# Even and odd lag sums, an on-chip decay table, and 35 unread products in the opening stage of a diffusion backbone

**Profiler page.** One profiled execution on the slowest core, in us unless ns is written; L12 is line 12 of the kernel. 1 busy time (PEld: TensorE's weight loads), 2 busy tenths in 40 slices (PEclk: granted clock), 3 DMA queues, 4 the chain that ended last, 5 costly groups with the idle time before them and its releaser, 6 DMA issues.

```text
span 1425.3 us, 18359 instructions
## 1 busy us (share of the span) xinstructions
PE 1394.5 (98%) x7256; PEld 1131.4 (79%) x7256; DVE 1040.4 (73%) x1251; ACT 568.5 (40%) x828; POOL 366.5 (26%) x341
## 2 busy tenths in 40 slices
PE   5999999999999999999999999999999999999998
PEld 1335888888888788888888888889888878899987
DVE  4294999999999878789888845556645677677554
ACT  2554223222222333444333412214435666666432
POOL 1000543443443021112111333443100155432000
PEclk9999999999999999999999999999999999999999
DMA  9998547455555574446465866651424442333674
GB/s 345 412 371 345 185 148 236 158 183 164 191 174 157 158 234 147 160 126 199 156 215 180 320 232 215 221 195 64 163 89 152 145 148 91 117 103 106 219 257 144
DMA packets 62214, 271.73 MB, mean 191 GB/s; under 512 B 6624, under 2 KB 12720, under 8 KB 42288
## 3 DMA queue, kind: packets, MB, share of 16 engines
q1 hardware_dynamic: 41952, 192.93, 38.6%
q0 software_dynamic: 20176, 77.61, 17.1%
HBM read 256.62 MB, written 13.90 MB: 190 GB/s over the span
## 4 chain that ended last, share of the span: by engine, by line
PE 86%; DVE 6%; DMA 4%; ACT 2%; issue 2%; POOL 1%; ACTq 0%; DVEq 0%; POOLq 0%
PE banks L1212 17%; PE banks L1213 17%; PE banks L1216 17%; DMA ada_ring<-in_ada_first 2%; PE banks L2432 2%; PE banks L2433 2%; PE banks L2438 2%; PE banks L2182 2%; PE banks L2185 2%; PE banks L2179 2%; PE banks L1410 2%; PE banks L2457 2%; DVE wl L1160 1%; DMA hybias<-in_hy_bias 1%; PE banks L582 1%
## 5 line engine op out<-in xcount | busy, mean ns | idle before, releaser
L1212 PE MATMUL banks<-xh,wh 128*128 128x512 f32 (+1 forms) x1264 | 459.3, 372 | 0.0
L1213 PE MATMUL banks<-xl,wh 128*128 128x512 f32 (+1 forms) x1264 | 454.8, 368 | 0.0
L1160 DVE TENSOR_TENSOR wl<-raw,wh 128x2048 fp32r<-128x2048 f32 (+1 forms) x125 | 285.1, 2281 | 99.9 <-ACT wh L1154 99.8
L1154 ACT ACTIVATE wh<-raw 128x2048 fp32r<-128x2048 f32 (+1 forms) x125 | 236.7, 1894 | 229.0 <-PE banks L1216 126.4
L1212 PEld LDWEIGHTS banks<-xh,wh 128*128 128x128 f32 x1264 | 238.2, 188 | 45.0 <-issue 5.7
L1216 PE MATMUL banks<-xh,wl 128*128 128x512 f32 (+1 forms) x1264 | 272.1, 368 | 0.0
L1213 PEld LDWEIGHTS banks<-xl,wh 128*128 128x128 f32 x1264 | 238.3, 189 | 38.9 <-issue 0.2
L1216 PEld LDWEIGHTS banks<-xh,wl 128*128 128x128 f32 x1264 | 221.1, 189 | 39.3
L440 POOL DMA_DIRECT2D ada_w<-in_ada_rest x128 | 70.0, 547 | 473.7 <-DVE ada_acc L429 310.4
L417 DVE SCALAR_TENSOR_TENSOR ada_acc<-ada_w,cond,ada_acc 128x1024 f32<-128x1024 f32 x120 | 167.9, 1399 | 4.4 <-DMA ada_w<-in_ada_rest 2.2
L429 DVE SCALAR_TENSOR_TENSOR ada_acc<-ada_w,cond,ada_acc 128x1024 f32<-128x1024 f32 x90 | 131.5, 1461 | 0.0
(11 more groups left out here) (406 smaller groups left out, 2161.9 us busy)
## 6 DMA issues: line engine op xcount, KB each, us to landing
ada_w<-in_ada_rest POOLq DMA_DIRECT2D x128, 512.0 KB, 4.2
raw<-in_ev_tiles SPq DMA_DIRECT2D x52, 1024.0 KB, 6.5
ada_ring<-in_ada_first SPq DMA_DIRECT2D x32, 1024.0 KB, 12.9
raw<-in_out_tiles SPq DMA_DIRECT2D x16, 1024.0 KB, 5.9
raw<-in_od_wide SPq DMA_DIRECT2D x16, 1024.0 KB, 4.9
raw<-in_od_gates SPq DMA_DIRECT2D x16, 1024.0 KB, 4.9
raw<-in_out_wide SPq DMA_DIRECT2D x16, 1024.0 KB, 5.7
hT<-in_hT POOLq DMA_DIRECT2D x4, 1024.0 KB, 11.9
```

The source lines that it names most:

```text
L1154: nc.scalar.activation(b.wh[:, t % 2, 0:width], b.raw[:, t % 2, 0:width], ACT.Copy).then_inc(s.hi_done, 1)
L1160: nc.vector.tensor_tensor(b.wl[:, t % 2, 0:width], b.raw[:, t % 2, 0:width], b.wh[:, t % 2, 0:width].bitcast(F32), ALU.subtract).then_inc( ...
L1212: nc.tensor.matmul(out, wh[:, k, :], b.xh[:, seg, k, :], start=(k == 0), stop=False)
L1213: nc.tensor.matmul(out, wh[:, k, :], b.xl[:, seg, k, :], start=False, stop=False)
```

**Timings so far.**

| what | us |
|---|---|
| time of the kernel, median of three | 1430.98 |
| lowest, highest | 1427.83, 1431.26 |
| the profiled execution's own time | 1427.1 |
| its span in the trace | 1425.3 |
| TensorE busy (share of the span) | 1394.5 (98%) |
| VectorE busy | 1040.4 (73%) |
| ScalarE busy | 568.5 (40%) |
| moved by DMA | 271.73 MB, 191 GB/s |
| granted TensorE clock | 1.0 of full speed |

**Computes.**

```python
sh_l, sc_l, g_l = jnp.split((jax.nn.silu(c) @ ada_w[i] + ada_b[i])[:, None, :], 3, axis=-1)
sh_c, sc_c, g_c = jnp.split(jax.nn.silu(c_ctx) @ ada_w[i] + ada_b[i], 3, axis=-1)
u_lat = _rmsnorm(h_lat, norm_g[i]) * (1.0 + sc_l) + sh_l
...
def _hyena_filters(L, w1, b1, f1, w2, b2, f2, w3):
    ...
    h = jnp.sin(f1.astype(F32) * (z @ w1.astype(F32) + b1.astype(F32)))
    h = jnp.sin(f2.astype(F32) * (h @ w2.astype(F32) + b2.astype(F32)))
    h = (h @ w3.astype(F32)).reshape(L, HYENA_ORDER, 2, B_WIDTH)
    deltas = jnp.linspace(DECAY_MAX, DECAY_MIN, B_WIDTH, dtype=F32)
    return h * jnp.exp(-t[:, None] * deltas[None, :])[:, None, None, :]

def _long_conv(u, h):
    L = u.shape[1]
    k = jnp.concatenate([h[:, 0], jnp.zeros_like(h[:1, 0]), h[:0:-1, 1]], axis=0)
    k = k / jnp.sum(jnp.abs(k), axis=0, keepdims=True)
    uf = jnp.fft.rfft(u.astype(F32), n=2 * L, axis=1)
    kf = jnp.fft.rfft(k, n=2 * L, axis=0)
```

**Change tried.**

- The 256 lags are ordered even first, odd second. The spectra need sums over even and over odd lags for half of the frequencies only; the other half are the sum's mirror. So each of the two spectra takes two products with one bank each in place of four, and VectorE adds and subtracts the two (`join_lags`), ScalarE copying the odd one out first.
- The decay table is made on the chip: two products spread a row, and four exponentials of ScalarE make the table. Its 1 MB load goes, and the lag table is half as large.
- The absolute sums are accumulated in 128 columns by 16 narrow products in place of four wide ones; one transpose in place of four. The tap is made from the kept sums by four small products of VectorE.
- The first small loads (identity, rows, small weights, the decay row) go alone: GpSimd's queue issues its loads only when they have landed. The filter weights come in two loads in place of four, and the bias in four small loads at the start in place of one in each group.
- The norm's spread row is kept in SBUF. GpSimd takes the scaling of eight of the sixteen hT tiles and twelve of the low parts from VectorE. The filter ticks and the shift ticks are moved.
- TensorE's queue gets 35 products of `ident` and 512 columns of `core` into bank 0, which nothing reads: behind pieces 0 to 8, in the numbers 4, 6, 4, 3, 3, 3, 3, 6, 3.

```diff
+    parity = np.concatenate([np.arange(0, L, 2), np.arange(1, L, 2)])
+    mirrored = np.concatenate([theta[:, :P], theta[:, :P - 1:-1]], axis=1)
...
-FILTER_TICK = (1, 6, 11, 16)
-STAGE_TICK = (0, 2, 3, 4)
+FILTER_TICKS = ((2, 3, 4, 5), (6, 8, 9, 10), (11, 13, 14, 15), (16, 18, 19, 20))
+AFTER_STORE = {1: [("low", 0), ("low", 1), ("low", 2), ("low", 3)],
+               2: [("low", 4), ("low", 5), ("scale", 8), ("scale", 9), ("low", 6), ("low", 7), ("scale", 10), ("scale", 11)],
+               3: [("scale", 12), ("scale", 13), ("scale", 14), ("scale", 15)] + [("low", k) for k in range(8, 12)]}
 SQUARE_TICK = 7
-SPLIT_HIGH = {20: 0, 26: 1}
+UNREAD = {0: 4, 1: 6, 2: 4, 3: 3, 4: 3, 5: 3, 6: 3, 7: 6, 8: 3}
+SPLIT_HIGH = {21: 0, 26: 1}
-SHIFT_TICK = {14: 0, 19: 1, 25: 2}
+SHIFT_TICK = {14: (0, 1), 15: (2, 3), 16: (4, 5), 18: (6, 7), 25: (8, 9, 10, 11)}
-SCALE_TICK = {11: (0, 1), 12: (2, 3), 13: (4, 5), 15: (6, 7), 17: (8, 9), 18: (10, 11), 20: (12, 13), 21: (14, 15)}
+SCALE_TICK = {11: (0, 1), 12: (2, 3), 13: (4, 5), 15: (6, 7)}
...
     @blk.gpsimd
     def _(pool):
+        pool.wait_ge(s.rows_in, 64)
         for o in range(2):
-            for side in range(2):
-                pool.dma_start(b.w3[o][64 * side:64 * side + 64, :],
-                               g.hy_w3[0, :, 2048 * o + BW * side:2048 * o + BW * side + BW]).then_inc(s.flt_in, 16)
-        pool.dma_start(b.decay[:], g.decay.rearrange("p (a c) -> p a c", a=2)).then_inc(s.flt_in, 16)
...
+            pool.dma_start(b.w3[o][:], g.w3[o]).then_inc(s.flt_in, 16)
+
+        bias = g.hy_bias.rearrange("a o (c j n) -> j a (o c) n", c=2, j=4)
+        for j in range(4):
+            pool.dma_start(b.hybias[32 * j:32 * j + 1], bias[j]).then_inc(s.flt_in, 16)
...
                 pe.wait_ge(s.flt_sd, 3 * f + 2)
-                for m in (1, 3):
-                    for h in range(2):
-                        last = nc.tensor.matmul(ps[2 + m // 2], b.lag[:, h, m * P:(m + 1) * P], b.flt_d[:, h, :],
-                                                start=(h == 0), stop=(h == 1))
-                    last.then_inc(s.k_mm, 1)
+                for odd in range(2):
+                    nc.tensor.matmul(ps[2 + odd], b.lag[:, odd, P:2 * P], b.flt_d[:, odd, :], start=True,
+                                     stop=True).then_inc(s.k_mm, 1)
...
             ada_matmuls(tick)
             if tick == 0:
-                pe.wait_ge(s.curved, 2)
+                pe.wait_ge(s.curved, 6)
                 nc.tensor.matmul(ps[3][0:64, 0:256], b.w2, b.mlp3[:], start=True, stop=True).then_inc(s.mlp_mm, 1)
             if tick % 4 == 0 and tick > 0:
                 ada_turn(tick // 4 - 1)
+            for _ in range(UNREAD.get(tick, 0)):
+                nc.tensor.matmul(ps[0], b.ident, b.core[:, 0:4 * P], start=True, stop=True)
...
+        for c in range(2):
+            act.wait_ge(s.colsT, 2 + c)
+            for odd in range(2):
+                a.activation(b.decay[:, odd, 512 * c:512 * c + 512], ps[4 + c], ACT.Exp,
+                             scale=b.cols[:, 278 + odd:279 + odd]).then_inc(s.curved, 1)
...
+        def join_lags(f, cosine):
+
+            even, odd = ps[2 + 2 * cosine], b.kstage[:, f % 2, 3 - cosine, :]
+            dve.wait_ge(s.odd_lags, 2 * f + cosine + 1)
+            v.tensor_tensor(b.kstage[:, f % 2, 1 - cosine, :], even, odd, ALU.add).then_inc(s.k_scaled, 1)
+            dve.wait_ge(s.k_scaled, 4 * f + 2 * cosine + 1)
+            parts = (even, odd) if cosine else (odd, even)
+            v.tensor_tensor(odd, *parts, ALU.subtract).then_inc(s.k_scaled, 1)
```

More of the change, by code:

```diff
@@ L74, in vector_rows @@
     place(2, 0, a["c"], a["c_ctx"], *(twice(a[n]) for n in ("hy_b1", "hy_f1", "hy_b2", "hy_f2")),
-          *(np.roll(a[n], HD // 2, axis=-1) for n in ("ev_qn_g", "ev_kn_g", "od_qn_g", "od_kn_g")))
+          *(np.roll(a[n], HD // 2, axis=-1) for n in ("ev_qn_g", "ev_kn_g", "od_qn_g", "od_kn_g")),
+          a["lag_times"])
     mlpw = np.zeros((64, 384), np.float32)
@@ L93, in weight_tiles, with filter_weights @@
                                      wide(up[:, :, HD:].reshape(512, 512))])}
+def filter_weights(a):
+    w3 = a["hy_w3"][0].reshape(64, 2, 2, BW).transpose(1, 2, 0, 3)
+    return {"w3": np.ascontiguousarray(w3).reshape(2, P, BW)}
 def rotation_gains(a):
@@ L159, in shape_constants @@
     tau = np.arange(P)[:, None].astype(np.float64) - (L - 1) / 2
+    parity = np.concatenate([np.arange(0, L, 2), np.arange(1, L, 2)])
+    mirrored = np.concatenate([theta[:, :P], theta[:, :P - 1:-1]], axis=1)
     def pairs(cos, sin):
         return np.stack([cos.reshape(-1, 2, P), sin.reshape(-1, 2, P)], axis=2).reshape(-1, 4, P)
-    lag = pairs(np.cos(t * theta), np.sin(t * theta)).reshape(2, P, 4 * P).transpose(1, 0, 2)
-    centred = pairs(np.cos(tau * theta), np.sin(tau * theta))
-    c["lag"] = np.ascontiguousarray(lag.reshape(P, 2 * 4 * P)).astype(f32)
+    angle = (t * theta[:, :P])[parity]
+    lag = np.concatenate([np.cos(angle), np.sin(angle)], axis=1).reshape(2, P, 2 * P).transpose(1, 0, 2)
+    centred = pairs(np.cos(tau * mirrored), np.sin(tau * mirrored))
+    c["lag"] = np.ascontiguousarray(lag.reshape(P, 2 * 2 * P)).astype(f32)
     c["fwd"] = np.ascontiguousarray(centred.reshape(P, 4 * P)).astype(f32)
@@ L174, in shape_constants @@
     z = np.concatenate([tn[:, None], np.cos(ang), -np.sin(ang)], axis=-1).astype(f32)
-    c["pos"] = np.ascontiguousarray(z.T)
+    c["pos"] = np.ascontiguousarray(z.T[:, parity])
     lo, hi = abs(np.log(1e-2)) / 1.5, abs(np.log(1e-2)) / 0.3
     deltas = np.linspace(hi, lo, BW, dtype=f32)
-    dec = np.exp(-tn[:, None] * deltas[None, :]).astype(f32)
-    c["decay"] = np.ascontiguousarray(dec.reshape(2, P, BW).transpose(1, 0, 2).reshape(P, 2 * BW))
+    c["fade"] = -deltas[None]
+    c["lag_times"] = tn[parity].reshape(2, P)
     return c
@@ L250, in sbuf_map @@
     b.kstage = put("kstage", "HL", 0, [P, 2, 4, 512])
+    b.fade = put("fade", "HL", 16 * K, [1, BW])
     b.flt_s = put("flt_s", "HL", 16 * K, [P, 2, 512])
@@ L253, in sbuf_map @@
     b.flt_abs = put("flt_abs", "HL", 24 * K, [P, 4, 512])
-    b.hybias = put("hybias", "C", 10 * K, [1, 512])
-    b.lag = put("lag", "EX", 4 * K, [P, 2, 512])
+    b.hybias = put("hybias", "C", 10 * K, [P, 4, P])
+    b.lag = put("lag", "EX", 4 * K, [P, 2, 256])
     ring = [put(f"ada_ring{i}", "ADA", 8 * i * K, [P, 2048]) for i in range(3)] + [put("ada_ring3", "C", 2 * K, [P, 2048])]
@@ L260, in sbuf_map @@
     b.mlp2 = put("mlp2", "S", 34 * K, [P, 256])
-    b.sabs = put("sabs", "S", 36 * K, [P, 512])
+    b.sabs = put("sabs", "S", 35 * K, [P, P])
+    b.spread = put("spread", "S", 36 * K, [P, 512])
     b.arow = put("arow", "S", 38 * K, [P, 2, 512])
@@ L480, in ada_store @@
         bias.unsqueeze(1).to_broadcast([P, vecs, 8]), ALU.add).then_inc(s.ada_stored, 1)
-FILTER_TICK = (1, 6, 11, 16)
-STAGE_TICK = (0, 2, 3, 4)
+FILTER_TICKS = ((2, 3, 4, 5), (6, 8, 9, 10), (11, 13, 14, 15), (16, 18, 19, 20))
+AFTER_STORE = {1: [("low", 0), ("low", 1), ("low", 2), ("low", 3)],
+               2: [("low", 4), ("low", 5), ("scale", 8), ("scale", 9), ("low", 6), ("low", 7), ("scale", 10), ("scale", 11)],
+               3: [("scale", 12), ("scale", 13), ("scale", 14), ("scale", 15)] + [("low", k) for k in range(8, 12)]}
 SQUARE_TICK = 7
-SPLIT_HIGH = {20: 0, 26: 1}
+UNREAD = {0: 4, 1: 6, 2: 4, 3: 3, 4: 3, 5: 3, 6: 3, 7: 6, 8: 3}
+SPLIT_HIGH = {21: 0, 26: 1}
 SPLIT_LOW = {21: 0, 26: 1}
-SHIFT_TICK = {14: 0, 19: 1, 25: 2}
+SHIFT_TICK = {14: (0, 1), 15: (2, 3), 16: (4, 5), 18: (6, 7), 25: (8, 9, 10, 11)}
 PAIR_TICK = {24 + n: [(i, 2 * (n % 4)), (i, 2 * (n % 4) + 1)] for n in range(7) for i in (n // 4,)}
 PAIR_REST = [(1, 6), (1, 7)] + [(i, k) for k in range(8, 12) for i in range(2)]
-SCALE_TICK = {11: (0, 1), 12: (2, 3), 13: (4, 5), 15: (6, 7), 17: (8, 9), 18: (10, 11), 20: (12, 13), 21: (14, 15)}
+SCALE_TICK = {11: (0, 1), 12: (2, 3), 13: (4, 5), 15: (6, 7)}
 def filter_stage(tick):
-    for f, first in enumerate(FILTER_TICK):
-        if tick - first in STAGE_TICK:
-            return f, STAGE_TICK.index(tick - first)
+    for f, ticks in enumerate(FILTER_TICKS):
+        if tick in ticks:
+            return f, ticks.index(tick)
     return None
@@ L511, in rows_kept @@
             order.append(("ada", tick // 4))
+        if tick == SQUARE_TICK + 4:
+            order.append(("spread", 0))
     return order.index((kind, n)) + 1
@@ L523, in _ @@
         sp.dma_start(b.mlpw[:], g.mlpw).then_inc(s.rows_in, 16)
+        sp.dma_start(b.fade[:], g.fade).then_inc(s.rows_in, 16)
         for p in range(ADA_PIECES):
@@ L556, in _, with low_part, scale @@
             pool.dma_start(b.hT[:, 4 * q:4 * q + 4, :], g.hT[:, 4 * q:4 * q + 4, :]).then_inc(s.x_in, 16)
+        def low_part(k):
+            pool.wait_ge(s.norm_high, k + 1)
+            nc.gpsimd.tensor_tensor(b.xl[:, :, k, :], b.nu[:, k % 2, :].rearrange("p (v t) -> p v t", v=2),
```

(112 more changed lines are left out.)

7 lines of the change are left out of this document (1 added, 6 removed).

**Forecast.** Transfers were taken to bound the opening stage after piece 9: from about 70 us, 53 us plus 2 us put piece 31 at 125 us against 126.97 us. Gains and delay about cancel, 1.5 us of gain: 1429.5 us, range 1423 to 1437.

**Effect.** The edit cost 1.2% of the run time.

The changed kernel took 1446.47 us (median of five runs, 1445.88 to 1447.3), the kernel before beside it 1430.98 us: a ratio of 1.0119, 95% interval 1.0109 to 1.013. It is slower by 15.5 us. The profiled execution of the changed kernel has a span of 1445.5 us, against 1425.3 us before, and the whole difference lies in the opening stage: the last of its products start at 160.89 us against 140.54 us, 20.4 us later, and the two spans differ by 20.2 us. That is more than 15.5 us because the profiled execution of the kernel before, at 1427.1 us, was one of its fastest; others of it took up to 1433.1 us.

A forecast was written before the change was run, and what follows sets the result against it.

The forecast's parts named there:

- The rest of the change brings the last piece about 6 us earlier: Opening stage: 1.25 MB fewer loads (about 3 us) and a vanished transfer dip (about 3 us) could bring the last piece 6 us earlier.
- The products take 31 us: In front of pieces 1 to 9: 35 added products of 512 columns, at about 0.88 us each, are 31 us.
- TensorE's waits take up 12 us: Before piece 9: TensorE had only gaps to fill, 3.26 us before piece 8 and a few like it, some 12 us.
- piece 9 is used at about 70 us: Opening stage: piece 9 should be used about 16 us later than before, with the remaining transfers counted from about 70 us.
- the delay is paid back as far as the transfers allow: After piece 9: the 20 us saved on the filters pays back lost transfer time only as far as transfers allow.
- only some 55 us of transfers are left: After piece 9: about 22 MB to land, some 53 us, plus 2 us of starved issue, putting piece 31 at 125 us.
- The ring did not run empty: Ring of five buffers: forecast to run empty behind the late piece 9, with transfers losing time at 50 to 70 us.
- The other side: First unread products at half the granted speed, TensorE five microseconds later still at piece 9: 1436 us; chance of slower 0.29.

**Why the prediction was wrong.**

The forecast was 1429.5 us, a gain of 1.5 us; the kernel lost 15.5 us. The main cause is the 35 unread products. They make TensorE 18.6 us late at piece 9 of the 32, and next to nothing behind it gives the time back. The changed kernel without them took 1428.23 us, with them 1446.47 us: 18.2 us. The same products put into the kernel before cost 18.5 us.

- **The rest of the change brings the last piece about 6 us earlier.** The direction is right, the size less sure. Without the unread products, and with GpSimd's new work back on VectorE, the kernel took 1424.15 us, 6.2 us less than the kernel before. In the traces of these two the last piece is only 2.7 us earlier (124.2 against 126.9 us); the traced execution of the kernel before was one of its fastest. GpSimd's part was not priced at all. It costs 4.1 us (1428.23 against 1424.15 us). At least a part of this is that VectorE's operations wait for whole operations of GpSimd: four products of one row took 5.29 us against 1.15 us.
- **The products take 31 us, TensorE's waits take up 12 us, and piece 9 is used at about 70 us.** The time came true: piece 9 was used at 70.3 us, and at 51.7 us without them. The products took somewhat more, 35.0 us, since the first four took 1.6 us each and not 0.9 us. The waits before piece 9 fell from 13.8 to 2.2 us, so they took up 11.6 us. That this is the predicted 12 us is partly luck: in the kernel before, to which the prediction looked, the waits between piece 0 and piece 9 are only 8.1 us, and there the same products made piece 9 23.1 us late. The shorter filters left TensorE more to wait for. With 16 products in place of 35 the kernel took 1431.23 us, only 3.0 us more than with none: they nearly fit into the waits, the other nineteen don't.
- **After piece 9 the delay is paid back as far as the transfers allow, and only some 55 us of transfers are left.** This step failed. It took 77.0 us from piece 9 to piece 31, against 73.4 us before. The sum took the transfers for the only limit, because the chain before carries 12.75 us for the load of one piece. But these 12.75 us are not a wait of TensorE. They run from the moment the piece's buffer was freed until it had landed, and TensorE had other work for all but 1.00 us of them. In the kernel before it stood idle for the ring 1.16 us in all between pieces 9 and 31:

```profile
115.09 1.06 PE L582 MATMUL banks<-ada_ring,condw 128*32 128x512 f32 x8 [0.16 <-DMA ada_ring<-in_ada_first]
...
118.75 1.06 PE L582 MATMUL banks<-ada_ring,condw 128*32 128x512 f32 x8 [1.00 <-DMA ada_ring<-in_ada_first]
```

That is about all that a late TensorE can get back. With the products put into the kernel before, piece 9 was 23.1 us late and piece 31 22.1 us; in the changed kernel a delay of 18.6 us at piece 9 (70.3 against 51.7 us) was one of 19.1 us at piece 31. The stretch between the two is as long with the products as without them: 77.0 and 76.5 us in the changed kernel, 72.0 and 73.0 us with GpSimd's work back on VectorE, 72.4 and 73.4 us in the kernel before. The ring did not run empty either: in the changed kernel no piece is waited for after piece 9, and the transfers fell to 207 GB/s from 70 to 80 us because TensorE had not yet freed their buffers. The 12.0 us that the lag products became shorter did not help: TensorE's time went into waits for VectorE, of 2.72 and 5.64 us, in stretches in which VectorE was busy 9.30 and 9.43 of 10 us.
- **The other side was named as 1436 us, by first products at half speed.** They did run slowly, but this is about 3 us of the 18. In the kernel before with the products the first four were as slow (6.13 us), every stretch had the full clock, and it lost as much.

The differences between the runs are 18.2 us for the unread products and 4.1 us for GpSimd's part, less 6.2 us for the rest. What limits the stretch between pieces 11 and 21 is not settled. With the joins of the lag sums cut to 16 columns the kernel gained 1.9 us, or 0.6 us against the kernel before of the same series, and VectorE was still busy 9.81 of 10 us. ScalarE's wait for a store of spectra, 3.61 us in the changed kernel, is the other candidate; no run took it away.

**What to carry to other kernels.**

Filler in an engine's in-order queue is free only up to the waits it stands in front of; add up those waits (11.6 us here) and price the rest in full, because a ring of buffers that is consumed late is also refilled late. A long transfer on the chain is not a long wait: of 12.75 us here the engine that used the data stood idle for 1.00 us. What a late engine can get back is the sum of its own idle times for transfers behind that point (1.16 us here), so read those in its timeline before counting on a payback. Before work moves from VectorE to GpSimd, look at which small operations of VectorE will run beside it with both inputs in SBUF, and price each at the length of one GpSimd operation.

**What the runs showed of the hardware.**

VectorE operations of one row and 128 columns, 0.29 us each alone (1.15 us for four), took 1.32 us each beside GpSimd's operations of 512 columns at about 1.34 us. Both of their inputs lie in SBUF. A join of lag sums of 512 columns, with one input in a bank of TensorE's products, took 0.68 us beside the same kind of operation, as it did alone.

In the kernel without unread products TensorE's granted clock was 0.66 from 40 to 50 us, with a wait of 3.81 us in it, and 1.00 from 70 to 90 us, with waits of 1.60 and 2.71 us. In the changed kernel it was 0.71 behind waits of 1.61 and 2.72 us, so the length of the waits alone did not tell what the clock would do. The products that kept it at 1.00 from 40 to 50 us cost more than the slow work: the kernel with the slow stretch was 18.2 us faster.
